# Half of the gate tiles move into the seven-product projection stage, and the attention stage is filled in half-size parts

### Which function is being tuned?

```python
u = rms_norm(h, norm_pre)
qa, ka, va, za, qg, kg, vg, zg, lr, ga, gg = split_cols(u @ w_in)   # ga, gg: 2048 columns each
oa = attn_prompt(qa, ka, va, attn_sinks)          # 16 heads, window of 3 chunks of 64, a sink per head
y_a = (oa * jax.nn.silu(za)) @ w_branch_attn
log_a = jax.nn.log_sigmoid(lr @ w_forget_up + b_forget) / GLA_TAU
og, new_state = gla_mix(qg, kg, vg, log_a, state)
y_g = (rms_norm(og, gla_norm).reshape(B, T, GLA_DV) * jax.nn.silu(zg)) @ w_branch_gla
merged = jax.nn.sigmoid(ga + b_gate[:D_MODEL]) * y_a + jax.nn.sigmoid(gg + b_gate[D_MODEL:]) * y_g
h = h + rms_norm(merged @ w_out, norm_post)
```

### What was edited?

Gate tiles 0 to 15 become eight more pairs of the projection stage (for both token groups, so 60 units instead of 44); after the recombination ScalarE takes the tanh in place and the pair is stored to the gates' scratch. The attention stage keeps 16 gate tiles. A half of 24 matmuls is issued as two parts of 12, and the steps are woven between the parts: 32 parts for blocks 0 to 5, and 20, 20 and 12 for the last three; the three tiles alone stay. The remake starts at the granularity of two pieces, behind each of the last three parts of a pass. In the forget units Abs, Exp and Ln go behind three successive weight blocks of ScalarE in place of one, and VectorE's last operation on them goes into the next unit.

```diff
+++ after.py
@@ -29,7 +29,9 @@
 
 
 MIX_W = 2 * GAW
-MIX_PAIRS = N_P // 2
+N_GATE = 32
+N_EARLY = 16
+MIX_PAIRS = (N_P + N_EARLY) // 2
 MIX_GROUPS = (1, 0)
 MIX = len(MIX_GROUPS) * MIX_PAIRS
...
@@ -42,13 +44,14 @@
 SUMS_AT = 12
 HELD_AT = 2
 X_FIRST = 5
-N_GATE = 32
+N_LATE = N_GATE - N_EARLY
+SUBS = 4
 N_OUT = D_MODEL // P
 
 
-ROW_GATE, ROW_BRANCH, ROW_OUT = N_P, N_P + N_GATE, N_P + N_GATE + N_OUT
+ROW_LATE, ROW_BRANCH, ROW_OUT = N_P + N_EARLY, N_P + N_GATE, N_P + N_GATE + N_OUT
 PASS_GATE = 0
-PASS_BRANCH = PASS_GATE + GA * N_GATE
+PASS_BRANCH = PASS_GATE + GA * N_LATE
 PASS_OUT = PASS_BRANCH + N_OUT
 N_IT = SEQ // P + 1
 BLOCKS = 8
@@ -58,7 +61,7 @@
 MASKED = -1e30
 ALONE = 3
 
-WITH_LAST = (11, 10, 8)
+WITH_LAST = (5, 5, 3)
 JOINED = (19, 21, 25, 23)
 LATE = (18, 19, 20, 21, 25)
...
 
-            half = N_GATE // 2
+            half = N_LATE // 2
             attend(0, 0, 0, half)
             attend(1, 0, half, half, again=1)
             with eng.Fori(1, GA - 1) as p:
@@ -426,7 +434,7 @@
             attend(N_IT - 3, GA - 1, 0, WITH_LAST[0], fresh=True)
             attend(N_IT - 2, GA - 1, WITH_LAST[0], WITH_LAST[1])
             attend(N_IT - 1, GA - 1, WITH_LAST[0] + WITH_LAST[1], WITH_LAST[2], nxt=False)
-            attend(None, GA - 1, N_GATE - ALONE, ALONE, nxt=False)
+            attend(None, GA - 1, N_LATE - ALONE, ALONE, nxt=False)
...
             def store_mix(n):
                 i, a = n % MIX_PAIRS, MIX_GROUPS[n // MIX_PAIRS] * MIX_W
-                sp.wait_ge(s_cm, 3 * n + 3)
-                sp.dma_start(p_dram[2 * i:2 * i + 2, :, a:a + MIX_W].rearrange("m p t -> p m t"), c_out).then_inc(s_st, 16)
+                if i < N_P // 2:
+                    sp.wait_ge(s_cm, 3 * n + 3)
+                    dst = p_dram[2 * i:2 * i + 2, :, a:a + MIX_W]
+                else:
+                    sp.wait_ge(s_mth, tanh_pairs(n + 1))
+                    dst = g_dram[2 * i - N_P:2 * i - N_P + 2, :, a:a + MIX_W]
+                sp.dma_start(dst.rearrange("m p t -> p m t"), c_out).then_inc(s_st, 16)
...
                 if n > 0:
                     store_mix(n - 1)
+                if FORGET_AT < n <= FORGET_AT + len(FORGET):
+                    store_forget(n - 1 - FORGET_AT)
                 if held_j is not None:
                     x_second(held_j)
                 if n + 1 < MIX:
@@ -550,8 +565,6 @@
                     load_held(5)
                 if held_j is not None:
                     store_held(held_j)
-                if FORGET_AT <= n < FORGET_AT + len(FORGET):
-                    store_forget(n - FORGET_AT)
...
 
             sp.wait_ge(s_last, 16 * len(FORGET))
-            sp.wait_ge(s_st, 16 * (TURN + T_GQ // 2))
+            sp.wait_ge(s_st, 16 * (MIX - 1))
             load_attention(0)
             sp.wait_ge(s_sum, 4 * (MIX - 1) + 3)
-            load_w(PASS_GATE, 0, ROW_GATE)
+            load_w(PASS_GATE, 0, ROW_LATE)
             sp.wait_ge(s_plo, MIX_Q)
-            load_w(PASS_GATE, 1, ROW_GATE)
-            load_w(PASS_GATE + 1, 0, ROW_GATE + 1)
+            load_w(PASS_GATE, 1, ROW_LATE)
+            load_w(PASS_GATE + 1, 0, ROW_LATE + 1)
...
                     if j == 1:
                         hi_mix(0, 1)
 
+            def mixed_tanh(n):
+
+                act.wait_ge(s_cset, 2)
+                act.wait_ge(s_cm, 3 * n + 3)
+                for m in range(2):
+                    t = 2 * (n % MIX_PAIRS) - N_P + m
+                    ins = act.activation(c_out[:, m], c_out[:, m], ACT.Tanh, bias=bg_half[:, t:t + 1], scale=0.5)
+                ins.then_inc(s_mth, 1)
+
             for n in range(MIX):
                 for q in range(N_Q):
                     if q == 1:
@@ -868,6 +893,8 @@
                         ge(act, s_post, 6 * (n - 2) + 5)
                         act.activation(s1_buf[n % 2], bank[0][:, 0:GAW], ACT.Copy).then_inc(s_s1, 1)
                     hi_ahead(n, q + 2)
+                    if q == 0 and n > 0 and (n - 1) % MIX_PAIRS >= N_P // 2:
+                        mixed_tanh(n - 1)
                     held_j = n - HELD_AT
                     if q == 3 and 0 <= held_j < HK:
                         act.wait_ge(s_ssq, 3 * held_j + 2)
@@ -879,22 +906,26 @@
                         act.wait_ge(s_tld[t % 2], 16 * (t // 2) + 16)
                         act.activation(tok_hi[t], tok_raw[t], ACT.Copy).then_inc(s_thi, 1)
                     b = n - FORGET_AT
-                    if q == 3 and 0 <= b < len(FORGET):
+                    if q in (3, 4, 5) and 0 <= b < len(FORGET):
                         i0, i1 = FORGET[b]
                         nq = P if i1 < N_IT else DEC
+                    if q == 3 and 0 <= b < len(FORGET):
                         ge(act, s_last, 16 * b)
                         for i in range(i1 - i0):
                             act.wait_ge(s_lmin, i0 + i + 1)
                             ins = act.activation(fexp[0:nq, i], bank[4 + i][0:nq, :], ACT.Abs)
                         ins.then_inc(s_labs, 1)
+                    if q == 4 and 0 <= b < len(FORGET):
                         act.wait_ge(s_labs, b + 1)
                         act.activation(fexp[0:nq, 0:i1 - i0], fexp[0:nq, 0:i1 - i0], ACT.Exp, scale=-1.0).then_inc(s_lexp, 1)
+                    if q == 5 and 0 <= b < len(FORGET):
                         act.wait_ge(s_lexp, b + 1)
                         act.activation(fexp[0:nq, 0:i1 - i0], fexp[0:nq, 0:i1 - i0], ACT.Ln, bias=1.0).then_inc(s_lln, 1)
 
 
             hi_w(PASS_GATE, 0, s_mp, MIX_Q - 1)
             hi_w(PASS_GATE, 1, s_mp, MIX_Q)
+            mixed_tanh(MIX - 1)
             act.wait_ge(s_mp, MIX_Q)
...
 
             def attend(it, p, m0, count, nxt=True, again=None, fresh=False):
                 kts, nch, nq = shape_of(it)
-                for steps, j in weave(2 * count, it):
-                    m, h = m0 + j // 2, j % 2
-                    unit = N_GATE * p + m
-                    if h == 0:
+                for steps, j in weave(SUBS * count, it):
+                    m, h, sub = m0 + j // SUBS, j // 2 % 2, j % 2
+                    unit = N_LATE * p + m
+                    if sub == 0 and h == 0:
                         if not (isinstance(unit, int) and unit == 0):
-                            hi_w(PASS_GATE + unit, 1, s_mg, 2 * unit)
-                    else:
-                        hi_w(PASS_GATE + unit + 1, 0, s_mg, 2 * unit + 1)
+                            hi_w(PASS_GATE + unit, 1, s_mg, SUBS * unit)
+                    elif sub == 0:
+                        hi_w(PASS_GATE + unit + 1, 0, s_mg, SUBS * unit + 2)
                     for s in steps:
                         step(s, it, nq, kts, nch)
                     if fresh and j == 0:
-                        remake(p, range(4, 8), unit - 1)
-                    if h == 0 and not (isinstance(unit, int) and unit == 0):
-                        gate_tanh(unit - 1, (m - 1) % N_GATE)
-                    if again is not None and j == 2 * count - 1:
-                        remake(again, range(0, 4), unit)
-                    if it is None:
-                        for n in range(B_SPLITS[j], B_SPLITS[j + 1]):
+                        remake(p, range(6, 8), unit - 1)
+                    if sub == 0 and h == 0 and not (isinstance(unit, int) and unit == 0):
+                        gate_tanh(unit - 1, (m - 1) % N_LATE)
+                    if again is not None and j >= SUBS * count - 3:
+                        i = 2 * (j - SUBS * count + 3)
+                        remake(again, range(i, i + 2), unit)
+                    if it is None and sub == 0:
+                        for n in range(B_SPLITS[j // 2], B_SPLITS[j // 2 + 1]):
                             hi_branch(n)
 
             sequence(act, attend)
-            gate_tanh(GA * N_GATE - 1, N_GATE - 1)
-
-
...
@@ -1263,6 +1295,14 @@
                 sum_weights(n, 3)
                 lo_mix(n, 2)
                 lo_held(n, 0)
+                b = n - 1 - FORGET_AT
+                if 0 <= b < len(FORGET):
+                    i0, i1 = FORGET[b]
+                    nq = P if i1 < N_IT else DEC
+                    dve.wait_ge(s_lmin, i1)
+                    dve.wait_ge(s_lln, b + 1)
+                    dve.scalar_tensor_tensor(out=fmin[0:nq, 0:i1 - i0], in0=fexp[0:nq, 0:i1 - i0], scalar=-1.0 / TAU, in1=fmin[0:nq, 0:i1 - i0],
+                                             op0=ALU.mult, op1=ALU.add).then_inc(s_la, 1)
 
                 sum_weights(n, 4)
                 if n == 0:
@@ -1341,11 +1381,6 @@
                 dve.tensor_tensor(c21, c21, r0, ALU.mult).then_inc(s_cm, 1)
                 if n == SUMS_AT:
                     spread(1, MIX_W, bank[6:8], rstd[:, 0:MIX_W])
-                if 0 <= b < len(FORGET):
-                    dve.wait_ge(s_lmin, i1)
-                    dve.wait_ge(s_lln, b + 1)
-                    dve.scalar_tensor_tensor(out=fmin[0:nq, 0:i1 - i0], in0=fexp[0:nq, 0:i1 - i0], scalar=-1.0 / TAU, in1=fmin[0:nq, 0:i1 - i0],
```

(98 more changed lines are left out.)

### Where does the old version spend its time?

How to read it: one execution, slowest core, us unless ns; L and a number is a source line. 1 busy time by engine, 2 the same in 40 slices (tenths; PEclk the granted TensorE clock), 3 DMA queues, 4 the chain that set the end, 5 groups by cost and what they waited for, 6 DMA issues and landing times.

```text
span 3068.2 us, 54194 instructions
## 1 busy us (share of the span) xinstructions
PE 2897.1 (94%) x21172; PEld 2796.5 (91%) x21172; DVE 1973.2 (64%) x3232; ACT 1189.6 (39%) x1900; POOL 86.3 (3%) x56
## 2 busy tenths in 40 slices
PE   7999999889999999989998999899889999999996
PEld 7999999888999989888897989788789999999996
DVE  7799777767777766656565666676663323455555
ACT  5343333444333355454445454544440000243331
POOL 0122000000000000000000000000000000000001
PEclk9999999999999999999998999999999999999998
DMA  3455334433434465565555556554573333556664
GB/s 120 141 193 175 122 123 154 160 112 124 126 121 132 128 197 166 167 192 151 173 163 173 162 170 176 165 175 138 151 248 107 120 106 116 162 176 191 189 183 146
DMA packets 241274, 475.08 MB, mean 155 GB/s; under 512 B 25616, under 2 KB 144656, under 8 KB 240160
## 3 DMA queue, kind: packets, MB, share of 16 engines
q1 hardware_dynamic: 241056, 472.13, 50.2%
HBM read 391.91 MB, written 80.67 MB: 154 GB/s over the span
## 4 chain that ended last, share of the span: by engine, by line
PE 50%; issue 37%; DVE 6%; DMA 3%; ACT 2%; POOL 1%; SPq 1%; POOLq 0%; ACTq 0%; DVEq 0%
PE bank L1719 24%; PE bank L1697 22%; DVE w_lo L1150 1%; DMA w_raw<-in_w_tiles 1%; DMA xs<-in_xT 1%; PE bank L1729 1%; ACT w_hi L834 1%; PE bank L1749 1%; DMA gate<-o_scratch 1%; POOL groot L1090 0%; DVE w_more L1169 0%; DVE w_more L1165 0%; DVE w_lo L1129 0%; POOL ring L1099 0%; DMA ring<-m_scratch 0%
## 5 line engine op out<-in xcount | busy, mean ns | idle before, releaser
L811 ACT ACTIVATE w_hi<-w_raw 128x1024 fp32r<-128x1024 f32 x384 | 405.7, 1057 | 887.6 <-PE bank L1697 729.8
L1129 DVE TENSOR_TENSOR w_lo<-w_raw,w_hi 128x1024 fp32r<-128x1024 f32 x384 | 470.0, 1224 | 359.7 <-ACT w_hi L811 358.4
L1697 PE MATMUL bank<-uh,w_hi 128*128 128x272 f32 x2048 | 627.4, 306 | 53.0 <-DVE w_lo L1129 35.2
L1697 PE MATMUL bank<-uh,w_lo 128*128 128x272 f32 x2048 | 601.4, 294 | 0.0
L1697 PE MATMUL bank<-ul,w_hi 128*128 128x272 f32 x2048 | 599.9, 293 | 0.0
L1719 PE MATMUL bank<-th,w_hi 128*128 128x272 f32 x1760 | 517.2, 294 | 28.7 <-DVE stage L1331 16.6
L1719 PE MATMUL bank<-tl,w_hi 128*128 128x272 f32 x1760 | 512.1, 291 | 0.0
L1719 PE MATMUL bank<-th,w_lo 128*128 128x272 f32 x1760 | 512.0, 291 | 0.0
L1697 PEld LDWEIGHTS bank<-uh,w_hi 128*128 128x128 f32 x2048 | 397.7, 194 | 82.5 <-DVE w_lo L1129 45.5
L1697 PEld LDWEIGHTS bank<-ul,w_hi 128*128 128x128 f32 x2048 | 396.6, 194 | 3.1 <-issue 1.9
L1697 PEld LDWEIGHTS bank<-uh,w_lo 128*128 128x128 f32 x2048 | 395.7, 193 | 0.0
(11 more groups left out here) (207 smaller groups left out, 4785.4 us busy)
## 6 DMA issues: line engine op xcount, KB each, us to landing
w_raw<-in_w_tiles SPq DMA_DIRECT2D x472, 512.0 KB, 4.0
w_more<-in_w_tiles SPq DMA_DIRECT2D x88, 512.0 KB, 3.6
p_scratch<-stage SPq DMA_DIRECT2D x44, 544.0 KB, 3.0
gate_scratch<-stage SPq DMA_DIRECT2D x128, 136.0 KB, 3.8
gate<-gate_scratch SPq DMA_DIRECT2D x32, 544.0 KB, 4.0
gl<-p_scratch SPq DMA_DIRECT2D x8, 1536.0 KB, 10.2
qa<-p_scratch SPq DMA_DIRECT2D x8, 1152.0 KB, 8.5
o_scratch<-ob SPq DMA_DIRECT2D x16, 512.0 KB, 5.4
```

What stands on the lines that cost most here:

```text
L811: act.activation(w_hi[:, h], w_raw[:, h], ACT.Copy).then_inc(s_whi, 1)
L1129: dve.tensor_tensor(w_lo[:, h], w_raw[:, h], w_hi[:, h].bitcast(f32), ALU.subtract).then_inc(s_wlo, 1)
L1697: ins = pe.matmul(out[:, 0:w], wt[:, h, k, :], ut[:, h * HK + k, 0:w], start=start and k == 0 and j == 0, stop=stop and k == HK - 1 and j ...
```

### How fast was the old version?

| | us |
|---|---|
| time before, median of 3 (lowest, highest) | 3064.57 (3063.74, 3073.1) |
| profiled execution, its own time | 3070.01 |
| its span | 3068.2 |
| PE busy | 2897.1 (94%) |
| DVE busy | 1973.2 (64%) |
| ACT busy | 1189.6 (39%) |
| matmuls in the span | 21172 |
| L1697 matmuls with uh, ul (gates), count | 3 x 2048 |
| L1719 matmuls with th, tl and uh, ul (projection) | 44 x 168 |
| projection stage ends, attention stage begins | 1067.9 |
| end of the norm of blocks 0, 1, 2, 3, 4 | 1191.1, 1329.2, 1478.6, 1618.5, 1772.4 |
| end of the norm of blocks 5, 6, 7, 8 | 1912.5, 2035.6, 2139.1, 2225.8 |
| blocks that contain a remake | 2, 4, 6 |

### What happened to the run time?

Faster: a run takes 1.1% less time than it did.

The changed kernel takes 3035.53 us (median of 4, 3030.09 to 3040.59) against 3067.57 us for the kernel before beside it: ratio 0.9894, 95% interval 0.9869 to 0.9919. That is 32 us less. The profiled execution after has a span of 3034.9 us, 33.3 less than before.

What follows compares the result with a forecast made beforehand. PE was taken to bound both stages, but attention not throughout, as the softmax loop becomes uncovered. 3064.6 us less 76 of savings plus 80 of new idle time gave about 3068 us, 3022 to 3108 for 8 in 10.

Steps and rivals of the forecast that it cites:

- a way out: Attention stage: chains overlap more than counted, only 45 us of new idle time appear, 3033 us; no separate chance given.
- Fewer matmuls, 49 us: Both stages: 3072 gate matmuls (390 us) leave attention, 2688 (341 us) join projection; 49 us less PE work.
- The forget stall, 22 us: Projection stage: five forget units each stall about 5 us; spreading Abs, Exp and Ln returns some 22 us.
- The finer remake, 5 us: Remake of the input, started in finer pieces: may give 5 us more.
- A softmax loop of 4.4 us a step that becomes uncovered, 8 us of new idle time in each of nine blocks and more in the last, 80 us in all: Attention's softmax steps: loop uncovered with half the filling, about 1 us in each of eight steps a block; some 80 us.
- Idle time taken as fixed: Full attention block of 140 us: beside 32 halves of 3.05 us, 42 us counted as attention itself, 1.6 a step.
- The last blocks: Last three attention blocks: more than 8 us of new idle time each, having only 20, 20 and 12 parts.
- The halved parts: Attention stage: with half the filling, PE comes round each of 26 steps in 1.9 + 1.6 = 3.5 us.

### Why was the prediction wrong?

The prediction was 3068 us with a range of 3022 to 3108 and no lean to either side; measured were 3035.5 us, 1.1% faster. The time lay in the range, but the likeliest case was 32 us off. The prediction had named a way out, chains that overlap more than counted so that only 45 us of idle time are new, and put it at 3033 us. That the time came so near to it is in part luck: the attention stage kept back 40 us, but the full blocks none of it and block 8 alone 23.9.

**Main cause of the measured outcome.** Most of the 32 us does not come from the gate tiles. Spreading Abs, Exp and Ln of the forget logs over three weight blocks, alone in the kernel before, took 26 us off (3042.2 us against 3068.2, ratio 0.9923), 22.1 of it in the projection stage. Moving half of the gate tiles and halving the parts without that spreading took off 5 us (3063.3 against 3068.7, ratio 0.9979). The two add up to the 32, within the noise. The move is worth 49 us of matmuls by count, and most of that is lost again because the attention stage keeps back 40: 44.9 in blocks 0, 6, 7 and 8 of 128 tokens (7.0, 9.1, 4.9 and 23.9) and 2.7 outside the blocks, less 7.7 that the five full blocks, 1 to 5, gained.

**Fewer matmuls, 49 us.** Right: 384 matmuls fewer, and the projection stage grew by 319.9 us, 341 for the new units less the forget stall.

**The forget stall, 22 us.** Right in mechanism and in size: with the spreading undone alone the stage ended 24.4 us later, with the spreading alone 22.1 us earlier. The stall was PE standing still while Abs, Exp and Ln ran on ScalarE ahead of the next weight block; the units that hold them went from 28.3 to 22.9 us.

**The finer remake, 5 us.** (The remake splits the input for the next 272 tokens anew; it now starts in smaller pieces.) Not shown by a run. The two full blocks with a remake took 10.3 and 13.9 us more than their neighbours before the change and 9.3 and 12.6 after, so the traces give it about 1 us a remake. In each block with a remake one wait of PE of 9 to 10 us for the first softmax is left.

**A softmax loop of 4.4 us a step that becomes uncovered, 8 us of new idle time in each of nine blocks and more in the last, 80 us in all.** This is the step that failed: the length of the loop, and with it the size of the idle time. In place of 80 us the attention stage kept back 40, and in the five full blocks, where 8 us each had been booked, none: PE is idle for 5.8 us of such a block before and for 5.6 after. The loop exists, but the trace of the changed kernel shows it 3.34 us long. On VectorE the sums of two successive steps start 3.34 us apart (start us, us); the two small operations ahead of ScalarE's part end at 1878.12:

```profile
1876.03 0.16 DVE L1417 TENSOR_TENSOR den<-rsum,esink 128x2 f32<-128x2 f32 x1
...
1877.96 0.16 DVE L1444 TENSOR_TENSOR snm<-nm,sink_sb 128x2 f32<-128x2 f32 x1
...
1879.37 0.16 DVE L1417 TENSOR_TENSOR den<-rsum,esink 128x2 f32<-128x2 f32 x1 [1.25 <-ACT esink L966]
```

The prediction had added up mean durations, and what it counted comes to 3.8 us with all the small operations, which leaves 0.6 us for handovers between engines. (It gave 0.7 us to the sum, the reciprocal and two scalings; the scalings alone are that, and the other two 0.32.) ScalarE's timeline of the same step (start us, us):

```profile
1878.16 0.51 ACT L963 ACTIVATE pb<-s,nm 128x256 f32<-128x256 f32 x1 [1.62 <-DVE snm L1444]
1878.57 0.19 ACT L963 ACTIVATION_READ_ACCUMULATOR pb<-s,nm 128x1 f32 x1
1878.66 0.49 ACT L963 ACTIVATE pb<-s,nm 128x256 f32<-128x256 f32 x1
1879.06 0.19 ACT L963 ACTIVATION_READ_ACCUMULATOR pb<-s,nm 128x1 f32 x1
1879.15 0.19 ACT L966 ACTIVATE esink<-snm 128x2 f32<-128x2 f32 x1
```

The five durations add up to 1.57 us, but from the first start to the last end it is 1.18, each instruction starting 0.10 us before the one ahead of it ends. The Trainium skill, in "ScalarE: Activation LUTs", section "What ACT_TABLE_LOAD costs", says that back-to-back ACTIVATEs overlap by about 93 ns; this trace agrees, with 0.10 us. The same holds on VectorE, where the two bias additions start 0.34 us apart and are recorded with 0.42 each. The handovers are 0.04 us from VectorE to ScalarE and 0.03 back. So of the 1.06 us that the estimate was too long, about 0.55 are handovers, 0.4 the overlaps on ScalarE and 0.1 VectorE's. With 3.34 us the loop is about as long as PE's round of a step, which the prediction put at 3.5 us: in a full block without a remake the steps follow each other in 3.33 to 4.30 us, three or four of seven at 3.33 to 3.35, and PE's waits for the softmax come to 2.4 to 3.0 us. Lengthened by one more pair of exponentials the loop came to 4.46 us, the length that had been assumed. The attention stage then kept back 97 us, where the prediction had 80, and the changed kernel took 3094.2 us (ratio 1.0085): the mechanism was right, and with the assumed length the change would have been a loss.

**Idle time taken as fixed.** The prediction booked all 42 us of a block that aren't filling as attention's own and only added new idle time. But 6 us of a full block's 140 were PE idle, nearly all of it because the lo parts of the weights came late (5.7 us in block 3; over the stage ScalarE waited 120.4 us for weights from memory and PE 33.8 us for their lo parts). After the change those waits are 0.7 and 2.5 us, which paid for PE's new waits for the softmax. With the steps placed as coarsely as before, PE's wait for the lo parts stayed at 3.0 us, so it is the number of loads that removed that one; ScalarE's wait came back to 39.1 us, so it needed the finer parts too. Blocks 1 to 5 therefore lost nothing and gained 7.7 us.

**The last blocks.** The prediction said that the last three lose more than the others, which is right: they kept back 37.9 us of the net 40. What it had no term for is PE's clock. In block 8, 23.9 us were kept back. PE's idle time grew by only 6.6 of them (8.5 us before, 15.1 after); the rest is time in which PE is busy, 64.7 us with 360 matmuls after against 78.2 with 602 before. The granted clock over the block fell from 0.94 to 0.70, and where it was 0.50, 12 gate matmuls in the chain that ended last took 3.02 us, where they take 1.51 at 1.00. With each gate matmul of the block issued twice (120 more before its norm, 15.2 us) the clock was 0.91 and the block took 80.0 us in place of 79.8: 7.6 us more of gate matmuls in the chain behind the softmax, and 6.3 less of attention's own, which ran faster. So taking matmuls away from there slowed down those that were left. Block 0 kept back 7.0 us: PE waits 10.0 us for the first softmax, whose bias waits 8.0 us for a constant from memory, where PE waited 5.8 before, with twice the filling to bridge it. That is 4.2 of the 7.0; the rest isn't traced.

**The halved parts.** The prediction took them as given. They are worth 36 us of the attention stage: with the steps placed at every second part, the kernel took 3079.1 us (ratio 1.0049), slower than before the change.

### What carries over to other kernels?

Read the length of a loop over several engines from start to start in a timeline, and not as a sum of mean durations with a guess for the handovers: here 4.4 us estimated against 3.34 real turned a forecast of a gain into one of a tie. When filling is taken out of a latency-bound stage, compare the loop with the filler's round step by step, split the filler as fine as the steps, and take the filling away where it is dense and not in a stretch where PE already idles (block 8 gave 7 us for 31 us of matmuls, as PE's granted clock fell with them). And look for the stall that a change mends on the side: a few small operations in front of the next weight block on an in-order engine cost 5 us a unit and were worth more than the restructuring.

### What did the runs show of the hardware that was not expected?

120 more matmuls in block 8 (480 for 360) raised PE's granted clock from 0.70 to 0.91 of full speed and changed the time by 0.2 us. That doesn't make the low clock free. In the chain that ended last 12 gate matmuls took 3.02 us in a stretch with a clock of 0.50, and 24 took 3.01 in a stretch at 1.00; in the chain behind the softmax the added ones cost 7.6 us and the faster clock gave 6.3 back. The Trainium skill, in "TensorE: Matmul & The Clock Gate", section "What's actually happening", says of the clock that "the default state is throttled, and activity releases the throttle"; the two runs agree, with the clock at its lower level (0.50, 1.2 GHz) in one stretch of the underfilled block and at 1.00 in that stretch with the filling doubled.

The same attention stage, unchanged, took 1157.9 and 1151.7 us in two profiled runs of kernels that differ only ahead of it. Differences of 6 us in that stage, between one profile and another, are therefore not to be read as effects.
